# Attention steps of a block kernel: third probability buffer, exponentials ahead of the turned copy, values one step later, no unread products

### What does this kernel compute?

```python
def masked_softmax(logits, mask):
    logits = jnp.where(mask, logits.astype(jnp.float32), NEG)
    m = jnp.max(logits, axis=-1, keepdims=True)
    e = jnp.exp(logits - m) * mask
    return e / jnp.maximum(jnp.sum(e, axis=-1, keepdims=True), 1e-30)
...
        ls = ls - sl[None, None, :, :, None, None] * dist_s.astype(jnp.float32)
        p_s = masked_softmax(ls.reshape(flat), mask_s.reshape(flat)).reshape(ls.shape)
        o_s = jnp.einsum('bqgrkl,bqgkld->bqgrd', p_s.astype(vs.dtype), vs)
...
        p_w = masked_softmax(lw, mask_w)
        o_w = jnp.einsum('bqgrs,bsgd->bqgrd', p_w.astype(vw.dtype), vw)
        o = gb[..., 0:1] * o_c + gb[..., 1:2] * o_s + gb[..., 2:3] * o_w
...
        l = jnp.einsum('bqhd,bshd->bhqs', qb, k).astype(jnp.float32) * scale
        l = l + (cb[..., None] - c[:, :, None, :])
        pr = masked_softmax(l, mask)
        o = jnp.einsum('bhqs,bshd->bqhd', pr.astype(v.dtype), v)
...
        mix = jnp.concatenate([rmsnorm(o_nsa, gn_nsa[i]), rmsnorm(o_fox, gn_fox[i])], axis=-1)
        h = h + mix @ w_out[i]
        h = h + moe(rmsnorm(h, ln2[i]), w_router[i], b_router[i], w_up[i], b_up[i],
                    w_down[i], b_down[i])
```

### What does the change do?

The probabilities get a third buffer in another part of the ring, and the maxima a third place. In ScalarE's order the copy of the turned probabilities of step n-1 comes after the exponentials of step n, and the copy of a finished branch comes after the exponentials of its step. TensorE's order is turn(n), values(n-1), scores(n+2). The unread products ahead of each turn are gone. VectorE's work on a finished branch comes one step later.

```diff
-        prob = view(slot01[:, 0:1536], (2, 2, COLS))
+        PROBS = 3
+        prob = view(slot23[:, 0:768 * PROBS], (PROBS, 2, COLS))
...
-        mx = view(m_small[:, 352:368], (2, 8))
+        mx = view(m_small[:, 488:512], (PROBS, 8))
...
             def turn(n):
-                pe.wait_ge(sem("att_raw"), n + 1)
-                pe_keep_running(ps[:, n % 2, 0:512], 512)
                 pe.wait_ge(sem("att_prob"), n + 1)
...
             for n in range(len(STEPS)):
                 turn(n)
+                if n >= 1:
+                    values(n - 1)
                 if n + 2 < len(STEPS):
                     scores(n + 2)
-                values(n)
+            values(len(STEPS) - 1)
...
                 v.wait_ge(sem("att_score_psum"), n + 1)
-                if n >= 2:
-                    v.wait_ge(sem("att_probT_psum"), n - 1)
+                if n >= PROBS:
+                    v.wait_ge(sem("att_probT_psum"), n - PROBS + 1)
...
-                if r == 2 and branch > SEL:
+                if r == 3 and branch > SEL:
                     v_att_branch(v, branch - 1)
...
             for n, (branch, r) in enumerate(STEPS):
-                if r == 1 and branch > SEL:
-                    out_of(branch - 1)
                 a.wait_ge(sem("att_top"), n + 1)
...
                 m.then_inc(sem("att_prob"), 1)
-                turn(n)
+                if r == 1 and branch > SEL:
+                    out_of(branch - 1)
+                if n >= 1:
+                    turn(n - 1)
+            turn(len(STEPS) - 1)
             a_load_table(a, ACT.Sqrt)
             out_of(FOX)
```

More of the change, by code:

```diff
@@ L1696, in turn @@
                         at = (3 * half_ + b) * P
-                        m = T.transpose(ps[:, 2, at:at + P], prob[:, n % 2, half_, b * P:(b + 1) * P], ident)
+                        m = T.transpose(ps[:, 2, at:at + P], prob[:, n % PROBS, half_, b * P:(b + 1) * P], ident)
                 m.then_inc(sem("att_probT_psum"), 1)
@@ L1734, in v_attention @@
                 v.wait_ge(sem("att_score_psum"), n + 1)
-                if n >= 2:
-                    v.wait_ge(sem("att_probT_psum"), n - 1)
+                if n >= PROBS:
+                    v.wait_ge(sem("att_probT_psum"), n - PROBS + 1)
                 for half_ in range(2):
                     h = head_of(branch, r, half_)
-                    raw, src = prob[:, n % 2, half_, :], ps[:, n % 2, 512 * half_:512 * half_ + COLS]
+                    raw, src = prob[:, n % PROBS, half_, :], ps[:, n % 2, 512 * half_:512 * half_ + COLS]
                     if branch == FOX:
@@ L1748, in v_attention @@
                 v.wait_ge(sem("att_raw"), n + 1)
-                top = view(mx[:, n % 2, 0:4], (2, TILES))
-                V.tensor_reduce(top[:, :, 0:1], prob[:, n % 2, :, 0:P], AX.X, ALU.max, negate=True)
-                link(v, V.tensor_reduce(top[:, :, 1:2], prob[:, n % 2, :, P:COLS], AX.X, ALU.max, negate=True))
+                top = view(mx[:, n % PROBS, 0:4], (2, TILES))
+                V.tensor_reduce(top[:, :, 0:1], prob[:, n % PROBS, :, 0:P], AX.X, ALU.max, negate=True)
+                link(v, V.tensor_reduce(top[:, :, 1:2], prob[:, n % PROBS, :, P:COLS], AX.X, ALU.max, negate=True))
                 scale = ones[:, 0:4] if branch == FOX else table("slopes")[:, 4 * r:4 * r + 4]
-                V.tensor_tensor(mx[:, n % 2, 4:8], mx[:, n % 2, 0:4], scale, ALU.mult).then_inc(sem("att_top"), 1)
+                V.tensor_tensor(mx[:, n % PROBS, 4:8], mx[:, n % PROBS, 0:4], scale, ALU.mult).then_inc(sem("att_top"), 1)
                 if n == 0:
                     v_compress_out(v)
-                if r == 2 and branch > SEL:
+                if r == 3 and branch > SEL:
                     v_att_branch(v, branch - 1)
@@ L1793, in a_attention @@
                     for t, (c0, c1) in enumerate(((0, P), (P, COLS))):
-                        m = A.activation(prob[:, n % 2, half_, c0:c1], prob[:, n % 2, half_, c0:c1], ACT.Exp,
-                                         bias=mx[:, n % 2, 4 + 2 * half_ + t:5 + 2 * half_ + t],
+                        part = prob[:, n % PROBS, half_, c0:c1]
+                        m = A.activation(part, part, ACT.Exp, bias=mx[:, n % PROBS, 4 + 2 * half_ + t:5 + 2 * half_ + t],
                                          scale=1.0 if branch == FOX else 2.0 ** -(h + 1),
```

### What does the profiler show before the change?

How to read it: one execution, slowest core, us unless ns; L and a number is a source line. 1 busy time by engine, 2 the same in 40 slices (tenths; PEclk the granted TensorE clock), 3 DMA queues, 4 the chain that set the end, 5 groups by cost and what they waited for, 6 DMA issues and landing times.

```text
span 1904.5 us, 23817 instructions
## 1 busy us (share of the span) xinstructions
PE 1755.1 (92%) x9756; PEld 1111.8 (58%) x9756; DVE 748.0 (39%) x1141; ACT 451.2 (24%) x692; POOL 13.3 (1%) x20
## 2 busy tenths in 40 slices
PE   8999999999999999999999898888898888987986
PEld 5799889798479988966543334333343333423332
DVE  3655567675265553154323231222222222213236
ACT  1544456212054441134211101001010000101103
POOL 0000000000000000000000000000000000000000
PEclk9999999999999999899899899999999999988998
DMA  9544441200544443122899999999999999999993
GB/s 395 217 199 189 195 158 68 87 2 1 221 194 198 194 192 140 49 84 72 340 400 428 427 427 426 429 428 424 428 429 428 428 428 428 428 428 427 427 427 160
DMA packets 41329, 545.22 MB, mean 286 GB/s; under 512 B 4736, under 2 KB 4864, under 8 KB 8608
## 3 DMA queue, kind: packets, MB, share of 16 engines
q1 hardware_dynamic: 39088, 536.22, 67.4%
q0 software_dynamic: 1872, 6.82, 1.0%
q10 hardware_dynamic: 288, 1.05, 0.1%
HBM read 540.92 MB, written 3.15 MB: 286 GB/s over the span
## 4 chain that ended last, share of the span: by engine, by line
PE 75%; DMA 18%; DVE 3%; ACT 2%; issue 1%; SPq 0%; DVEq 0%; ACTq 0%
DMA ring<-experts_dram 18%; PE ps L536 6%; PE ps L2190 5%; PE ps L2167 5%; PE ps L2251 4%; PE ps L2212 4%; PE ps L651 3%; PE ps L650 3%; PE ps L649 3%; PE ps L725 3%; PE ps L723 3%; PE ps L724 3%; PE ps L1219 3%; PE ps L1437 2%; PE ps L2304 2%; PE ps L2238 2%
## 5 line engine op out<-in xcount | busy, mean ns | idle before, releaser
L778 DVE TENSOR_TENSOR ring_split<-ring,ring_split 128x1024 fp32r<-128x1024 f32 x156 | 187.2, 1223 | 128.8 <-ACT ring_split L830 128.8
L2190 PE MATMUL ps<-ring,arena 128*32 128x512 f32 x1152 | 159.5, 704 | 83.2 <-DMA ring<-experts_dram 83.1
L2684 DVE TENSOR_SCALAR arena<-ps 128x512 f32<-128x512 f32 (+1 forms) x38 | 21.5, 565 | 495.6 <-PE ps L2190 202.7
L830 ACT CAST ring_split<-ring 128x1024 fp32r<-128x1024 f32 x156 | 160.4, 1047 | 166.6 <-PE ps L725 92.0
L2212 PE MATMUL ps<-ring,arena 128*128 128x512 f32 x384 | 167.4, 594 | 0.2 <-DMA ring<-experts_dram 0.2
L2990 ACT ACTIVATE arena<-arena 128x512 f32<-128x512 f32 (+1 forms) x38 | 20.1, 530 | 575.7 <-DVE arena L2684 575.7
L2190 PEld LDWEIGHTS ps<-ring,arena 128*32 128x32 f32 x1152 | 41.5, 127 | 190.3 <-issue 184.5
L723 PE MATMUL ps<-arena_split,ring_split 128*128 128x256 f32 x512 | 145.4, 284 | 0.0
L725 PE MATMUL ps<-arena_split,ring_split 128*128 128x256 f32 x512 | 145.0, 283 | 0.0
L724 PE MATMUL ps<-arena_split,ring_split 128*128 128x256 f32 x512 | 144.5, 282 | 0.0
L2212 PEld LDWEIGHTS ps<-ring,arena 128*128 128x128 f32 x384 | 73.1, 191 | 88.4 <-issue 86.4
(11 more groups left out here) (438 smaller groups left out, 2532.6 us busy)
## 6 DMA issues: line engine op xcount, KB each, us to landing
ring<-experts_dram SPq DMA_DIRECT2D x192, 2048.0 KB, 20.0
ring<-weights_dram SPq DMA_DIRECT2D x55, 2048.0 KB, 11.6
row_buf<-rows_dram POOLq DMA_DIRECT2D x13, 512.0 KB, 10.0
ring<-weights_dram SPq DMA_DIRECT2D x3, 1024.0 KB, 11.0
tab<-tables_dram SPq DMA_DIRECT2D x1, 2160.5 KB, 31.8
tab<-weights_dram SPq DMA_DIRECT2D x1, 1536.0 KB, 25.7
gate_mid<-weights_dram SPq DMA_DIRECT2D x1, 1536.0 KB, 28.0
x<-tokens_dram SPq DMA_DIRECT2D x1, 1024.0 KB, 4.9
```

The source lines that it names most:

```text
L778: V.tensor_tensor(low, raw, high, ALU.subtract).then_inc(sem("part_low"), 1)
L830: A.copy(split_buffer(MLP_SPLIT_SLOT, buffer)[0], raw).then_inc(sem("part_high"), 1)
L2190: ins = T.matmul(view(bank(0)[TINY * q:TINY * q + TINY], (2, 256)), xs_of(4 * c + d, j)[:, 0:TINY], w[q // 2][:, d, :, 256 * (q % 2):256 * ...
```

### How fast was the old version?

| | before |
|---|---|
| time, median of 3 runs | 1905.39 us (1904.49 to 1906.96) |
| span of the profiled execution | 1904.5 us |
| busy PE / DVE / ACT, whole span | 92% / 39% / 24% |
| attention steps, 836 to 887 us: busy PE / DVE / ACT | 46.23 / 30.08 / 33.75 us of 51.00 |
| granted TensorE clock there | 1.00 |
| 1020 to 1900 us (experts): DMA share | 0.98 |

### What was expected?

The prediction took one chain, on TensorE through twelve attention steps, to bound the kernel, with shifts carried to the end one to one. Steps +1.0, start 0.6 and end 0.7 summed to +2.3 us: 1907.8 us, range 1904.5 to 1919.

### Faster or slower?

Run time went up by 0.79%.

The changed kernel takes 1920.93 us (median of 4 runs, 1918.77 to 1921.16) against 1905.04 us: 15.9 us more, ratio 1.0079 with a 95% interval of 1.0065 to 1.0093. Its profiled execution has a span of 1919.2 us.

What follows compares the result with a forecast made beforehand.

Steps and rivals of the forecast that it cites:

- the same: Verdict on the whole kernel: predicted 1907.8 us counts as the same time as before, chance 0.47.
- The round at full clock: Attention steps: two steps form a chain of 3.09 + 2.27 + 1.87 + 0.80 = 8.03 us, against 2 x 4.01 before.
- forecast 1.6: First to last turn: 11 x 0.09 = +1.0 us for longer steps, about 0.6 for the first turned copy's wait.
- forecast 0.7: End of the attention: 0.7 us more, since the values of step 10 now stand behind the last turn.
- the two beats: Attention steps: TensorE's own work, 4.01 us a step with unread products, or the new chain, estimated at 4.1 a step.
- the strongest way to a slower end: Attention steps: without unread products TensorE at half clock, 3.09 becomes 6.2 us, half the steps, about 1920 us; slower had 0.41.
- the likeliest case: Whole kernel: new chain sets the attention's beat, estimated 4.1 us a step; +2.3 us in all, 1907.8 us.
- The row that the prediction took the low clock from: Profile row cited for TensorE's granted clock of 0.68, where the prediction claimed narrow products and idle time.

### Why was the prediction wrong?

The prediction was 1907.8 us (its terms add up to 1907.7), "the same", with a range to 1919; measured were 1920.93 us against 1905.04, a ratio of 1.0079.

**Main cause.** Without the unread products (the matmuls on constants ahead of each turn, which the change removed) TensorE ran at half clock (1.2 instead of 2.4 GHz) for about half of the attention steps (mean granted clock 0.75 against 1.00 before), and the new order had put all of its work of a step into the chain that sets the beat, so that the half clock counted in full. Of the 13.45 us by which the stretch from the first turn to the turning of the mixed output grew, 11.3 go away when the products are put back and nothing else is changed (69.67 to 58.40 us; the whole kernel from 1920.93 to 1908.5, which is 2.2 us above the kernel before as measured alongside). The other 2.2 us are about what the new order costs at most: a stretch at half clock of about 3.4 us is still in them.

**The round at full clock was sized rightly.** The prediction added 2.3 us, from a round of two steps of 8.03 us: TensorE's work of a step (turn, values, scores), VectorE, the exponentials and the copy behind them. In the changed kernel one such round ran at a clock of 1.00 from end to end, and took 8.05 us (from the turn at 862.89 to that at 870.94 us). With the products put back the attention was 2.18 us longer than before, 1.97 from first to last turn (forecast 1.6) and 0.2 behind (forecast 0.7). That this total comes so close to 2.3 is in part luck: a stretch at half clock is in it, and TensorE's own work with the products is again about 4.01 us a step, so that this run can't tell the two beats apart.

**The step that failed was to keep the clock out of the sum.** It stood there only as the strongest way to a slower end, at about 1920 us, close to what was measured, but the likeliest case was worked out at full clock and the chance of slower was put at 0.41. The steps before ran at 1.00 with products that nobody read, and the change both removed them and made TensorE wait; that was reason to price the low clock in the sum, where it stood at nothing. The row that the prediction took the low clock from (0.68 from 925 to 935 us) has TensorE busy for 9.32 of 10 us: narrow products it shows, but hardly idle time. With the products ahead of the first six turns only, the clock was 1.00 from 849 to 873 us and 0.50 from there on, in one and the same run. The Trainium skill, page "TensorE: Matmul & The Clock Gate", section "Part 1: The HAM clock gate", says "the default state is throttled, and activity releases the throttle"; these runs agree with it in so far as the clock was 1.00 with all the products and 0.50 to 0.95 without (12 us windows from 849 to 897 us), but a high share of busy time did not release it: with the products ahead of the first six turns only, the clock was 0.51 and 0.50 from 873 to 897 us while TensorE was busy for 11.70 and 10.88 of 12 us.

**What half clock costs was a little oversized per step and missed behind the steps.** The prediction's way to 1920 us doubled 3.09 us of TensorE work a step to 6.2, in half of the steps; measured were 1.51 of turn, 2.46 of values and 1.62 of scores, 5.6 us, and the steps grew by 8.46 us together. Not counted were the stretch behind the last turn, where two steps' values stand one behind the other (6.31 us at a clock of 0.50 against 3.31 at 1.00 with the products put back), and the 32 fillers behind the attention, matmul instructions on constants that stand in both kernels to bridge a wait (8.74 us against 6.96). The turning of the mixed output follows right behind them, in the kernel before too (at 893.01 us, when VectorE worked on the mixed output until 893.66), so what they lose to the clock counts in full. The two errors point opposite ways, and that the about 1920 us of this rival came so close is in part luck.

**Neither half of the change does this alone.** The products taken out of the kernel before gave 1905.57 us, a ratio of 0.9993 (0.9984 to 1.0003): the steps became 4.29 us shorter, TensorE was busy 87% of them (36.54 of 41.87 us) and the clock held until about 872 us; then it fell too, and 3.4 us were given back behind the steps, 2.5 of them in the 32 fillers. The new order with the products cost 0.11% (0.00 to 0.21). Only both together cost 0.79%: in the changed kernel TensorE waited up to 2.82 us at a stretch, and its clock over the steps was 0.75. With the scores issued ahead of the values, and no products, it was 0.89 over the steps and the kernel took 1914.16 us.

**What stays open.** Which wait lets the clock fall isn't settled. Behind the same wait of 2.82 us ahead of the second turn the clock fell in the changed kernel (0.86 from 837 to 849 us) and did not with the scores issued ahead of the values (1.00 there); with the products put back, which cut that wait to 1.76 us, it fell there all the same (0.86). In the old order without products it fell behind waits of at most 1.03 us, and waits of 1.03 us stand in the kernel before as well, where the products were and the clock stayed at 1.00 over the steps. So in these runs the products were not enough at every wait, and not needed at every one. A third buffer alone was not tried.

### What carries over to other kernels?

Work that nobody reads can be what holds TensorE's clock: here 0.92 us of it a step was worth 11.3 us in the new order, and no measurable time in the old one. Before it is removed, price the rest of the stretch at both clocks, and count the stretches behind it, fillers included. When steps are reordered, follow one round through all engines: work that is moved ahead of something another engine is waiting for (here 1.55 us of values ahead of the scores that VectorE needs) becomes part of the chain, and a dip of the clock then counts in full.

### What did the runs show that was not expected?

A kernel that did less and waited more had slower matmuls: turns of 1.51 us instead of 0.85. The clock can hold for a while without the products and then stay down: in the changed kernel with the products ahead of its first six turns only, the last of them ended by 859 us, it was still 1.00 in the window of 861 to 873 us, where TensorE was busy for 7.75 of 12 us, and 0.51 in the next, where it was busy for 11.70.
